# RWKV-7 recurrence: the inverse's transpose from VectorE's 32x32 transposes, and two sets of elementwise operations on GpSimd

### What does this kernel compute?

```python
def step(s, inp):
    r_t, w_t, k_t, v_t, a_t, b_t = inp
    sa = jnp.einsum('bhvk,bhk->bhv', s, a_t)
    s = s * w_t[:, :, None, :] + sa[..., None] * b_t[:, :, None, :] + v_t[..., None] * k_t[:, :, None, :]
    y = jnp.einsum('bhvk,bhk->bhv', s, r_t) if emit else None
    return s, y
...
# k_eff = k * (1 + (a - 1) * k_a) for each direction
bonus = jnp.sum(r * (k_effs[0] + k_effs[1]) * r_k, axis=-1, keepdims=True) * v
```

### What does the change do?

Levels 0 to 3 form only X by 16 products; XT is no longer formed on TensorE nor copied by ScalarE, but by one transpose instruction of VectorE over the 128x512 tile (in 32x32 blocks), after ScalarE's copy of X. Level 4 forms only XT, as before. The pair level's XT[0], a mask product of VectorE before, is formed by GpSimd, and so are the four operations per column of the bonus term's inputs, with the constants multiplied together beforehand. The banks of the levels are fixed within a chunk. The stationary operand of level 0 no longer waits for the pair level.

```diff
+                def turned(i, n):
+                    dve.wait_ge(A.free, A.jobs[("X", l, i, n)])
+                    dve.transpose(XT[1], X[1]).then_inc(turned_ready, 1)
...
                 def inverse_doubled(i, n):
-                    x, t1 = (swapped(XT[1]), swapped(T1)) if n else (compact(XT[0]), compact(T1))
+                    x, t1 = swapped(XT[n > 0]), swapped(T1)
                     if n:
-                        pe.wait_ge(A.free, A.jobs[("XT", l, i, n - 1)])
-                    elif i:
-                        pe.wait_ge(A.free, A.jobs[("XT", l, i - 1, 4)])
-                    if n < 4:
-                        A.done(("X", l, i, n))
-                    A.done(("XT", l, i, n))
+                        pe.wait_ge(turned_ready, seen(turned_ready))
+                    else:
+                        pe.wait_ge(pairs_ready, seen(pairs_ready))
+                        if i:
+                            pe.wait_ge(A.free, A.jobs[("XT", l, i - 1, 4)])
+                    A.done(("X" if n < 4 else "XT", l, i, n))
                     for q in range(8):
                         if q % 4 == 0:
                             pe.wait_ge(S.free, S.jobs[("T1", l, i, n, q // 4)])
-                        if n < 4:
-                            for h in range(2):
-                                ins = mm(pair(grown_bank(i, n), q, h), x(q, h), t1(q, h), True, True)
-                                if (q, h) == (7, 1):
-                                    ins.then_inc(A.full, 1)
                         for h in range(2):
-                            last = mm(pair(turned_bank(i, n), q, 1 - h), t1(q, h), x(q, h), True, True)
+                            if n < 4:
+                                last = mm(pair(grown_bank(i), q, 1 - h), x(q, h), t1(q, h), True, True)
+                            else:
+                                last = mm(pair(turned_bank(i), q, 1 - h), t1(q, h), x(q, h), True, True)
                     last.then_inc(A.full, 1)
...
                         if n < 4:
-                            copied(X[1], grown_bank(i, n))
+                            copied(X[1], grown_bank(i))
                         else:
-                            copied(G, grown_bank(i, n))
-                        copied(XT[1 + n // 4], turned_bank(i, n))
+                            copied(G, grown_bank(i))
+                            copied(XT[2], turned_bank(i))
...
                         if i < NCH - 1:
                             dve.wait_ge(A.full, A.jobs[("G", l, i - 1)])
                             rates_in(l, i + 1)
+                        turned(i, 0)
+                        if i < NCH - 1:
                             operands(l, i + 1)
                         masked(i, 1)
                         if not (l == 1 and i - 1 < 4):
                             emitted(i - 1)
                         if i < NCH - 1:
                             responses(l, i + 1)
+                        turned(i, 1)
                         state(i - 1)
                         if i <= 4:
                             bonus_out(i - 1)
...
                     kept(i, 0, 2)
+                    turned(i, 2)
                     if i + 2 < NCH:
                         centre(l, i + 2)
-                    if i < 4:
-                        bonus_keys(l, i)
                     kept(i, 2, 4)
                     masked(i, 3)
                     kept(i, 4, 6)
+                    turned(i, 3)
                     if i < NCH - 1:
                         begin_inverse(i + 1)
                     kept(i, 6, 8)
                     masked(i, 4)
                     if i < NCH - 1:
                         begin_turned(i + 1)
-                    if i < 4:
-                        bonus_in(l, i)
...
+            def bonus(l, j):
+                t = bonus_tmp
+                if j:
+                    pool.wait_ge(V_.free, V_.jobs[("bonus", l, j - 1)])
+                step(ptt(t, Ra[:, 0, j, :], Ra[:, 1, j, :], ALU.add))
+                step(pool.tensor_scalar(t, t, cv3[:, j:j + 1], cv2[:, j:j + 1], ALU.mult, ALU.add))
+                step(ptt(t, t, Rk[:, j, :], ALU.mult))
+                step(ptt(t, t, Rr[:, j, :], ALU.mult), bonus_ready)
+
+            def recurrence(l):
+                XT = lent_tiles(l)[3]
+                four = lambda x: x.rearrange("p (d q w) -> p d q w", d=2, q=4)
+                for i in range(NCH):
+                    pool.wait_ge(S.free, S.jobs[("gram", l, i, "LT")])
+                    step(ptt(four(XT[0]), four(LTs[i % 2]), masks[:, M_PAIR_T, :, :].unsqueeze(2).to_broadcast([128, 2, 4, CH]),
+                             ALU.mult), pairs_ready)
+                    if i < 4:
+                        bonus(l, i)
```

More of the change, by code:

```diff
@@ L220, in trunk @@
         cvec = sb("cvec", [128, 32])
-        sink8, cv2, cv1 = cvec[:, 8:16], cvec[:, 16:20], cvec[:, 24:28]
+        sink8, cv2, cv1, cv3 = cvec[:, 8:16], cvec[:, 16:20], cvec[:, 24:28], cvec[:, 28:32]
         RS = sb("RS", [128, 2, T])
@@ L431, in trunk @@
         at_ready = sem("at_ready")
-        dve_step = sem("dve_step")
+        dve_step, pool_step = sem("dve_step"), sem("pool_step")
         to_pe_a = sem("act_to_pe")
@@ L445, in trunk @@
         operands_ready, responses_ready = sem("chunk_operands_ready"), sem("chunk_responses_ready")
-        inverse_ready, state_ready = sem("inverse_begun"), sem("state_ready")
+        pairs_ready, state_ready = sem("turned_pairs_ready"), sem("state_ready")
+        turned_ready = sem("inverse_turned")
         bonus_ready = sem("bonus_ready")
@@ L539, in level_banks, with grown_bank, turned_bank @@
         def level_banks(i, n):
[L540 to L546, removed]
+            return [banks[6 * (i % 2)], banks[1]]
+        def grown_bank(i):
+            return banks[6 - 6 * (i % 2)]
+        def turned_bank(i):
+            return banks[6 * (i % 2)]
         solved_bank, gram_bank = banks[2], banks[7]
@@ L831, in narrow @@
                 return last
-            def compact(x):
-                return lambda q, h: pair(x, q, h)
             def swapped(x):
@@ L858, in value_turned @@
                     c = CH * (i if q < 4 else BWD[i])
-                    last = mm(pair(gram_bank, q, h), Rv[64 * h:64 * h + 64, q % 4, c:c + CH],
+                    last = mm(pair(gram_bank, q, 1 - h), Rv[64 * h:64 * h + 64, q % 4, c:c + CH],
                               eye[64 * h:64 * h + 64, 64 * h:64 * h + 64], True, True)
@@ L872, in gram @@
                     ba, aa = BK[i % 2][64 * h:64 * h + 64, q, 0:64], pair(MV[:, i % 2, 0, :], q, h)
-                    return mm(pair(bank, q, h), *((aa, ba) if what == "X" else (ba, aa)), True, True)
+                    return mm(pair(bank, q, 1 - h), *((aa, ba) if what == "X" else (ba, aa)), True, True)
                 def level(i, n, beside=None):
@@ L878, in level @@
                     else:
-                        pe.wait_ge(inverse_ready, seen(inverse_ready))
+                        pe.wait_ge(S.free, S.jobs[("gram", l, i, "LT")])
                         if i:
@@ L891, in level @@
                         for h in range(2):
-                            ins = mm(pair(bank, q, 1 - h if n else h), pair(LTs[i % 2], q, h), pair(X[n > 0], q, h), True, True)
+                            ins = mm(pair(bank, q, 1 - h), pair(LTs[i % 2], q, 1 - h), pair(X[n > 0], q, 1 - h), True, True)
                         if q % 4 == 3:
@@ L937, in from_state @@
                 def from_state(i):
-                    right = grown_bank(i, 4)
+                    right = grown_bank(i)
                     bank = None
@@ L942, in from_state @@
                         bank = y_bank(i)
-                    pe.wait_ge(A.free, A.jobs[("XT", l, i, 3)])
+                    pe.wait_ge(A.free, A.jobs[("X", l, i, 3)])
                     if i:
@@ L1777, in recurrence @@
                         if n == 2:
-                            stacked_in(slice(64, 128), gram_bank, 0)
+                            stacked_in(slice(64, 128), gram_bank, 1)
                         if n < 4:
-                            copied(X[1], grown_bank(i, n))
+                            copied(X[1], grown_bank(i))
                         else:
-                            copied(G, grown_bank(i, n))
-                        copied(XT[1 + n // 4], turned_bank(i, n))
+                            copied(G, grown_bank(i))
+                            copied(XT[2], turned_bank(i))
                         if n in (2, 3) and i + 2 < NCH:
@@ L2368, in recurrence_inputs @@
                 dve.wait_ge(A.free, marks[("rate", l, 7)])
-                v(TS(cv2, V(l, "k_a"), -2.0, 2.0, ALU.mult, ALU.add), wait=False)
+                v(TS(cv2, V(l, "k_a"), -2.0, 2.0, ALU.mult, ALU.add))
+                v(TT(cv2, cv2, V(l, "r_k"), ALU.mult), wait=False)
+                v(TT(cv3, V(l, "k_a"), V(l, "r_k"), ALU.mult), wait=False)
                 v(TS(cv1, V(l, "k_a"), -1.0, 1.0, ALU.mult, ALU.add))
```

(13 more changed lines are left out.)

### Where does the old version spend its time?

How to read it: one execution, slowest core, us unless ns; L and a number is a source line. 1 busy time by engine, 2 the same in 40 slices (tenths; PEclk the granted TensorE clock), 3 DMA queues, 4 the chain that set the end, 5 groups by cost and what they waited for, 6 DMA issues and landing times.

```text
span 2891.8 us, 63838 instructions
## 1 busy us (share of the span) xinstructions
PE 2785.9 (96%) x29030; PEld 1672.3 (58%) x29030; DVE 1191.4 (41%) x2524; ACT 685.4 (24%) x1425; POOL 3.0 (0%) x7
## 2 busy tenths in 40 slices
PE   7999999999999999999998999989999999999997
PEld 4467777445777888864577787863333333333332
DVE  4777565444546444237786564431111011011101
ACT  2345312544322111013454126520000000000000
POOL 0000000000000000000000000000000000000000
PEclk9999999999999999999999999999999999999999
DMA  7100143212232433232000442459999999999995
GB/s 293 59 3 4 47 148 122 66 44 84 91 127 78 146 117 90 80 120 84 30 4 5 168 160 96 148 218 348 413 364 365 415 359 378 400 364 412 364 379 199
DMA packets 188786, 534.55 MB, mean 185 GB/s; under 512 B 6112, under 2 KB 80096, under 8 KB 171104
## 3 DMA queue, kind: packets, MB, share of 16 engines
q1 hardware_dynamic: 187440, 526.21, 48.5%
q0 software_dynamic: 1072, 4.19, 0.4%
HBM read 528.29 MB, written 2.10 MB: 183 GB/s over the span
## 4 chain that ended last, share of the span: by engine, by line
PE 92%; DVE 3%; ACT 2%; issue 1%; SPq 1%; DMA 0%; DVEq 0%; ACTq 0%
PE bank L583 68%; PE bank L711 12%; PE bank L1357 8%; PE bank L829 2%; PE bank L1219 1%; SPq L3014 1%; ACT WR L1647 1%; DMA rep<-in_repeated 0%; ACT ar L1647 0%; PE bank L948 0%; DVE WR L2480 0%; DVE RS L2351 0%; PE bank L1519 0%; DVE ar L2410 0%; ACT L1647 0%
## 5 line engine op out<-in xcount | busy, mean ns | idle before, releaser
L583 PE MATMUL bank<-AT,WR 128*128 128x512 f32 (+1 forms) x1408 | 519.9, 519 | 6.3 <-ACT AT L1647 3.7
L1647 ACT ACTIVATE ar<-bank 128x256 f32<-128x256 f32 (+2 forms) x338 | 155.1, 463 | 1533.4 <-PE bank L583 1026.5
L583 PE MATMUL bank<-WR,ar 128*32 128x512 f32 (+1 forms) x4464 | 444.5, 555 | 1.6 <-DVE ar L2923 1.6
L583 PE MATMUL bank<-ar 128*32 128x512 f32 (+6 forms) x3990 | 429.6, 509 | 9.7 <-ACT ar L1647 5.7
L583 PEld LDWEIGHTS bank<-AT,WR 128*128 128x128 f32 x1408 | 262.4, 191 | 212.5 <-issue 196.4
L583 PEld LDWEIGHTS bank<-ar 128*32 128x32 f32 (+3 forms) x3990 | 176.1, 124 | 248.3 <-issue 236.4
L583 PEld LDWEIGHTS bank<-WR,ar 128*32 128x32 f32 x4464 | 143.7, 110 | 288.4 <-issue 285.8
L1647 ACT ACTIVATE WR<-bank 128x512 f32<-128x512 f32 (+1 forms) x224 | 125.1, 593 | 200.2 <-PE bank L583 166.7
L583 PE MATMUL bank<-AT,ar 128*32 128x512 f32 (+1 forms) x1456 | 151.4, 561 | 11.9 <-ACT AT L1647 11.9
L2933 DVE TENSOR_TENSOR YB<-YB,bank 128x512 f32<-128x512 f32 x28 | 18.0, 684 | 343.3 <-PE bank L583 343.3
L2941 DVE TENSOR_TENSOR ar<-ar,bank 128x512 f32<-128x512 f32 (+1 forms) x48 | 29.8, 621 | 286.5 <-PE bank L583 285.1
(11 more groups left out here) (368 smaller groups left out, 3296.6 us busy)
## 6 DMA issues: line engine op xcount, KB each, us to landing
WR<-in_moe_w_down SPq DMA_DIRECT2D x27, 2048.0 KB, 15.2
WR<-in_ada_w SPq DMA_DIRECT2D x20, 2048.0 KB, 8.2
ar<-in_moe_w_down SPq DMA_DIRECT2D x20, 2048.0 KB, 14.7
WR<-in_w_in SPq DMA_DIRECT2D x18, 2048.0 KB, 8.9
WR<-in_moe_w_gate SPq DMA_DIRECT2D x18, 2048.0 KB, 17.0
WR<-in_moe_w_up SPq DMA_DIRECT2D x15, 2048.0 KB, 16.2
WR<-in_moe_w_up SPq DMA_DIRECT2D x18, 1536.0 KB, 7.8
WR<-in_moe_w_gate SPq DMA_DIRECT2D x15, 1536.0 KB, 9.1
```

What stands on the lines that cost most here:

```text
L583: return pe.matmul(o, lhsT, rhs, start=first, stop=last)
L1647: return act.activation(out, in_, func, **k)
```

### How long did it take before?

| what | value |
|---|---|
| median of 3 runs | 2892.42 us (2891.69 to 2894.26) |
| profiled execution, its span | 2891.8 us |
| TensorE (PE) busy | 2785.9 us, 96% |
| VectorE (DVE) busy | 1191.4 us, 41% |
| ScalarE (ACT) busy | 685.4 us, 24% |
| GpSimd (POOL) busy | 3.0 us |
| recurrence of layer 0, 178 to 350 us | PE 154.91, DVE 123.35, ACT 84.93 us busy |
| recurrence of layer 1, 1440 to 1612 us | PE 154.08, DVE 124.47, ACT 85.86 us busy |

### What did the forecast say?

The prediction took each chunk as bound by a loop between TensorE, VectorE's mask and ScalarE's copy. Fourteen chunks by 0.8, plus 8 by 0.4, minus 4, gave about 10 us more: 2902 us, range 2884 to 2916.

### What happened to the run time?

The kernel now needs 0.81% more time.

The change makes the kernel slower: 2917.95 us median (2914.61 to 2921.06) against 2893.34 us (2891.69 to 2898.59) beside it, a ratio of 1.0081 with a 95% interval of 1.0066 to 1.0095. The profiled execution of after has a span of 2912.7 us, 20.9 us more than the profiled one of before.

What follows compares the result with a forecast made beforehand.

Steps and rivals of the forecast that it cites:

- a loop between the engines: Each chunk runs from TensorE to VectorE's mask, back, and to ScalarE's copy; TensorE's 20.95 us busy includes mere waiting.
- at level 3 the transpose holds back the predicated copy: Level 3, VectorE: the 0.73 us copy runs after the transpose; level 4 starts later, losing about 0.8 us in 14 chunks.
- At levels 0 to 2 the transposes fill VectorE's short idle times: VectorE, levels 0 to 2: transposes fit into idle time, losing 0.4 us per chunk without bonus inputs, in 8 chunks.
- None where these left: Levels 0 to 2, chunks whose bonus inputs left VectorE (four of eight): the transposes cost no time.
- the removed products give back about 0.54 us per level: TensorE, four of five levels: dropping the second set of 16 products saves about 0.54 us each, 2.2 us per chunk.
- The gains of 1 us at the start and in the last chunk of each layer: Start and last chunk of each layer: about 1 us gained at each, 4 us subtracted in the sum.
- GpSimd well ahead of its readers: GpSimd's operations are long but come well ahead of their readers; the sum gives them no cost.
- The strongest other case: TensorE's queue sets the pace; half of 2.2 us per chunk returns in 16 chunks, 18 us, 2875 us; faster: 0.25.

### Why was the prediction right in direction and too small?

The prediction said slower, 2902 us, 10 us more, with a range of 2884 to 2916; measured were 2917.95 us, 23 us more by the ratio 1.0081 (1.0066 to 1.0095), just above the range.

The main cause of the outcome is the place of the four VectorE transposes of a chunk. Each stands ahead of work that does not need it, and waits there for ScalarE's copy of the grown inverse. In layer 0 these waits come to 23.1 us over 28 transposes. The work behind it then stands between the transpose and the next mask, on the loop that paces the chunk. With the four moved directly ahead of the masks, the same instructions took 2874.8 us, ratio 0.9929 (0.9910 to 0.9949): 44 us less than the change, 21 us less than the kernel before.

Point by point:

- That the chunk is a loop between the engines, and TensorE's busy share does not show capacity at its limit, was right: with the same instructions in another order on VectorE, a chunk without bonus work took 20.63 us instead of 23.45.
- That at level 3 the transpose holds back the predicated copy which frees the bank for level 4 was right in mechanism and near in size. Level 4 was to start 1.4 us after ScalarE's copy; it started 1.50 us after it. The price was 0.8 us in 14 chunks, 11 us. With these two instructions exchanged, 14 us came back (ratio 1.0032, 1.0022 to 1.0042). From mask to mask, level 3 to 4 grew by 7.7 us in twelve chunks (chunks 1 to 6 of both layers), 0.65 us each.
- "At levels 0 to 2 the transposes fill VectorE's short idle times" is the step that failed. It was priced at 0.4 us in 8 chunks, 3 us. With only these three transposes moved behind their neighbours, 22 us came back (ratio 1.0004, 0.9995 to 1.0014). The idle times before (in chunk 5 of layer 0, 0.82 and 0.32 us ahead of the masks of levels 1 and 2) lay ahead of a mask, waiting for TensorE; those of the change lie ahead of a transpose, waiting for ScalarE, 1.13, 0.37 and 0.70 us in the same chunk, and VectorE's work after them can no longer run in the time that was idle. These three distances between masks grew by 0.79, 0.51 and 0.33 us in that chunk, and by 19.6 us in the twelve chunks, nearly all of it from level 0 to 1 (14.0 us) and from 1 to 2 (6.0).
- "None where these left", that is no loss in chunks whose bonus inputs moved to GpSimd, was wrong as well: 12.3 of these 19.6 us fall in the six of the twelve chunks that had bonus inputs. Chunk 2 of layer 0 went from 23.67 to 26.50 us, with 0.90, 0.80 and 0.16 us in the same three distances.
- That the removed products give back about 0.54 us per level, 2.2 us per chunk, did not hold either. It counted 16 products as half of the 1.16 us of both sets. The 16 that are left show 1.15 us at levels 1 to 3 of all 16 chunks, and from the first start to the last 0.93 us where both sets showed 0.94: the second set had run beside the first at no cost in time. So ScalarE's copy at level 3 did not come 0.54 us earlier; it began 1.80 to 1.81 us after the start of the mask, and before 1.81 us at the least and 2.1 us in the middle of 16 chunks.
- The gains of 1 us at the start and in the last chunk of each layer, 4 us in all, mostly did not come. From the end of VectorE's last predicated copy ahead of the first mask to that mask, layer 0 went from 3.54 to 2.63 us, but layer 1 from 3.62 to 3.73; the last chunk, first mask to last, took 17.76 and 17.78 us instead of 17.32 and 17.38. What the sum left out is the stretch from level 4 to the next chunk, 5.4 us shorter in the twelve chunks.
- GpSimd well ahead of its readers was right: with GpSimd's part alone the kernel before took 2892.03 us, ratio 0.9989 (0.9979 to 0.9999); without it, with the rest of the change, the ratio was 1.0097 (1.0078 to 1.0117). What it left out is that a GpSimd operation can hold up VectorE: some 3.7 us of the change, told below, which went away when the transposes of levels 0 to 2 were moved and may be part of those 22 us.
- The strongest other case, half of the removed TensorE time coming back (18 us, 2875 us), is close to the 2874.8 us of the kernel with the four transposes moved, but by luck. The removed products had cost no time; and of the 14.7 us by which that kernel's twelve chunks are shorter than those of the kernel before, 14.1 lie between level 4's mask and the next chunk, a stretch from which no product was removed. What shortened it was not tested.

The sums over twelve chunks are from one trace of each kernel.

### What carries over to other kernels?

When an operation moves to an in-order engine, price its place in the queue: take the time at which its input arrives, and ask what already stands behind it that could have run in the meantime. Put the newcomer after that work, directly ahead of what needs it. Here a 0.71 us transpose that waited 1.13 us ahead of 1.8 us of unrelated work (level 0) lengthened its stretch by 0.79 us in one chunk and by 1.2 us on average of twelve, more than its length. A sign of this is a longer span in which none of the engines on the loop does much more: TensorE and ScalarE were busy for 9 and 30 us less, VectorE for 1200.8 us instead of 1191.4.

When instructions are taken out of a group, do not price them by their number: half of the products of a level took 1.15 us where all of them had taken 1.16.

### What did the runs show of the hardware?

A VectorE operation with two SBUF inputs was delayed by GpSimd's in the change, which the prediction had not counted. `centre` (L2395, preparation of a later chunk), 0.66 us in chunks 4 and 5, took 1.27 to 1.28 us in chunks 1 to 3 of both layers, where GpSimd's bonus operations fall on it. Timeline of after, VectorE, then GpSimd:

```profile
196.90 1.28 DVE L2395 TENSOR_TENSOR ar<-ar 128x520 f32<-128x520 f32 x1
```

```profile
196.35 1.27 POOL L2989 TENSOR_TENSOR ar<-ar 128x512 f32<-128x512 f32 x1
197.70 1.61 POOL L2990 TENSOR_TENSOR ar<-ar 128x512 f32<-128x512 f32 x1
```

The first GpSimd operation ends at 197.62 us and `centre` 0.56 us later, at 198.18; the next GpSimd operation takes 1.61 us instead of 1.27. Six such cases by 0.6 us are 3.7 us, and they lie between masks: from level 2 to 3 it is 5.14 us in these chunks of layer 0 and 4.52 us in chunks 4 and 5. Which of the two is delayed goes by which began first. With the transposes moved `centre` began ahead of GpSimd's operation and kept its 0.69 us, and GpSimd's took 1.64 us; with GpSimd's part alone it was so too, but in chunk 0 of layer 0 another VectorE operation of two SBUF inputs, begun after GpSimd's, took 1.10 us instead of 0.68. The Trainium skill says in "SBUF — State Buffer", section "SBUF: two separate sides", that VectorE and GpSimd share a port pair which the one that starts first holds for its whole instruction, a VectorE operation with two SBUF inputs only against a GpSimd operation that reads SBUF. This trace agrees.

GpSimd's 128x512 float32 tensor_tensor took 1.27 us where VectorE's of that size takes 0.68 to 0.69, 1.8 to 1.9 times. The Trainium skill, "GPSIMD Engine Reference", section "Performance versus the Vector engine", has 1.96 times for 2048 elements; the ratio here, at 512, is slightly lower.
